# Blocks in groups of 1, 2, 2 and 3 instead of four groups of two, in a layer with attention, pooling and expert retrieval

## What was changed

- Group sizes are 1, 2, 2 and 3 blocks. Group 0 loses its split into a first and a second block, and the held tiles; the samples join group 2.
- In block 0, four slots of eight have their v row added on VectorE; in every later block still two of eight.
- With three blocks the 16 gates no longer fit their buffer (`BIG` is 4608 columns, which was 4640). In group 3 twelve are computed ahead of the merge (all 16 in the others), and the last four gate units are ordered behind the fourth merge unit, and each waits for a merge step that frees its place. Merge results stay in the gates' places instead of `xm`.
- Pool windows are taken channel group by channel group; in group 0 a second attention pass has its own PSUM and SBUF; the `pj` banks are now the halves of a third wide bank.
- The planned times are set anew: group 1 starts at batch 0.5 instead of 15.

```diff
-SIZES = (2, 2, 2, 2)
+SIZES = (1, 2, 2, 3)
-WITH = 1
+WITH = 2
-BIG = 16 * (SAMP + GN) + 32
+BIG = 36 * P
+LATE = 4
+def order(g):
+    units = list(range(UNITS))
+    if SIZES[g] > 2:
+        late = units[POS_UP - LATE:POS_UP]
+        units = units[:POS_UP - LATE] + units[POS_UP:POS_UP + LATE] + late + units[POS_UP + LATE:]
+    return units
+def first_gates(g):
+    return rank(g, POS_UP) - POS_GATE
+DVE_TURNS = [(1, 3, 5, 7) if n == 0 else (3, 7) for n in range(len(PEERS))]
+ON_DVE = [j % 8 in DVE_TURNS[n] for n in range(len(PEERS)) for j in range(N_SLOTS[n])]
 def on_dve(s):
-    return s % 4 == 3
+    return ON_DVE[s]
...
-STEPS = [[(u, 0, 1) for u in range(4)] + [(u, 1, SIZES[0]) for u in range(4)] + [(u, 0, SIZES[0]) for u in range(4, 16)]]
-STEPS += [[(u, 0, n) for u in range(16)] for n in SIZES[1:]]
+STEPS = [[(u, 0, n) for u in range(16)] for n in SIZES]
...
         self.g = g
+        self.q = 0.65 if g == 1 else 1.0
...
         if g == 1:
-            begin += 15
+            begin += 0.5
...
+def gate_area(g, c):
+    n = c if c < first_gates(g) else 2 * (c - first_gates(g)) + 1
+    return n * gate_width(g)
...
+                    if pos >= POS_GATE + first_gates(g):
+                        act.wait_ge(m_ready, g * N_UP + pos - POS_GATE - first_gates(g) + 1)
...
-                    V.tensor_tensor(xm[:, j, c0:cz], ga, gb, ALU.add).then_inc(m_ready, 1)
+                    V.tensor_tensor(ga, ga, gb, ALU.add).then_inc(m_ready, 1)
```

More of the change, by code:

```diff
@@ L1 @@
 from contextlib import ExitStack
+from itertools import accumulate
 import concourse.bass as bass
@@ L128, in __init__ @@
         self.g = g
+        self.q = 0.65 if g == 1 else 1.0
         n = SIZES[g] * P
         wide = n + (SAMP if g == WITH else 0)
-        items = [("start", 0, 3.5 if g else 0)]
+        blocks = SIZES[g] + (g == WITH)
+        turns = passes(g) + (g == 0)
+        cost = {}
         for pos in range(POS_GATE):
[L133 to L142, removed]
+            cost[pos] = n + (0 if g else X0 if pos < POS_Q else SAMP)
+        for pos in range(POS_GATE, POS_UP):
+            cost[pos] = wide + (turns * 400 / first_gates(g) if pos - POS_GATE < first_gates(g) else 0)
+        for pos in range(POS_UP, POS_OUT):
+            cost[pos] = wide
+        for pos in range(POS_OUT, POS_QRY):
+            cost[pos] = blocks * P
+        items = [("start", 0, 3.5 if g > 1 else 0)]
+        for pos in ORDER[g][:POS_QRY]:
+            if pos == POS_GATE:
+                items.append(("attention", 0, 0))
+            if pos == POS_UP:
+                items.append(("mix", wide / 2, 1.6 * self.q))
+            if pos == POS_OUT:
+                items.append(("merged", 0, 1.8 * self.q))
+            items.append((pos, cost[pos], 0))
+        items.append(("norm", 0, (1.6 + 1.2 * blocks) * self.q))
         items += [(("query", k), (wide + 32 * SIZES[g]) if g else 0, 0) for k in range(len(STEPS[g]))]
@@ L186, in attention @@
     def attention(self, i, f):
-        period = (self.place["mix"] - self.place["attention"] - 0.5) / (passes(self.g) + (self.g == 0))
-        return self.place["attention"] + 0.3 + (i + f) * period
+        at = self.place["attention"]
+        if self.g == 0:
+            return at + FIRST_ATTENTION[f][i] * (self.place[POS_GATE + 1] - self.place[POS_GATE])
+        period = (self.place["mix"] - at - 0.5) / passes(self.g)
+        return at + 0.3 + (1.0 if i == 0 and f < 0.2 else 0.0) + (i + f) * period
+FIRST_ATTENTION = {0.02: (0.0, 0.01, 1.95), 0.15: (0.1, 0.3, 2.5), 0.25: (0.2, 0.4, 2.6), 0.35: (1.0, 2.1, 3.5),
+                   0.55: (2.0, 3.4, 4.8), 0.7: (2.9, 4.95, 6.95), 0.8: (3.3, 5.3, 7.3), 0.9: (3.95, 5.95, 8.95),
+                   0.96: (4.4, 6.4, 9.4)}
 CLOCKS = [Clock(g) for g in range(GROUPS)]
@@ L242, in score_area, with gate_width @@
 def score_area(g, b, u):
[L244 to L248, removed]
+    if b < 0:
+        return 32 * P + u // 4 * P
+    if b == 2:
+        return None
+    return (16 * P if b and g == WITH else BIG - 16 * P if b or g == 0 else 0) + u * P
+def gate_width(g):
+    return SIZES[g] * P + (SAMP if g == WITH else 0)
+def gate_area(g, c):
+    n = c if c < first_gates(g) else 2 * (c - first_gates(g)) + 1
+    return n * gate_width(g)
 def scores_before(g, c):
[L253 to L256, removed]
+    a, z = gate_area(g, c), gate_area(g, c) + gate_width(g)
+    over = 0
+    for b in list(range(SIZES[g - 1])) + [-1] * (g - 1 == WITH):
+        n = SAMPLES if b < 0 else peer_of(FIRST[g - 1] + b)
         for k, (h0, h1) in enumerate(BY[n]):
@@ L505, in load_group @@
                     load_xt(g)
-                    load_unit(g, WR - 1)
-                for pos in range(WR if g else 8, POS_UP):
+                for pos in ORDER[g][(WR - 1 if g > 1 else 0) if g else 8:]:
+                    if pos == POS_OUT:
+                        load_rows(g)
                     load_unit(g, pos)
[L509 to L519, removed]
+                    if pos == POS_UP + WR - 1:
+                        load_ln1(g)
+                    if g == 0 and pos == POS_UP:
+                        load_xt(1)
+                    if g == 0 and pos == POS_OUT + N_OUT - 1:
+                        store_states()
                     if g == WITH and pos == POS_QRY + WR:
@@ new lines, in attention @@
+                k = pass0(g) + i
+                b, kv = divmod(i, 2)
+                yield t.attention(i, 0.35)
+                act.wait_ge(max_ready, k + 1)
+                for h in range(HPK):
+                    s = probs(i, g)[:, h * 256:(h + 1) * 256]
+                    nc.scalar.activation(s, s, ACT.Exp, bias=anm[:, i % 2, h:h + 1],
+                                         accum_out=aden[:, i % 2, h:h + 1])
+                nc.scalar.activation(ads[:, i % 2, :], ads[:, i % 2, :], ACT.Exp).then_inc(exp_done, 1)
@@ new lines, in attention @@
+                yield t.attention(i, 0.8)
+                act.wait_ge(pt_ready, k + 1)
+                if k:
+                    act.wait_ge(o_ready, k)
+                nc.scalar.activation(PT, wide[1][:, :], copy).then_inc(pt_evac, 1)
+                yield t.attention(i, 0.96)
+                act.wait_ge(o_ready, k + 1)
+                rows = slice(HD * kv, HD * kv + HD)
+                nc.scalar.activation(qT[rows, :, first_col(g) + b * P:first_col(g) + (b + 1) * P],
+                                     wide[0][rows, 0:512].rearrange("p (c n) -> p c n", c=4), copy)\
+                    .then_inc(o_evac, 1)
@@ L713, in sample_attention @@
             def sample_attention():
-                t = CLOCKS[0].attention(passes(0), 0.0)
-                period = CLOCKS[0].attention(1, 0.0) - CLOCKS[0].attention(0, 0.0)
-                yield t + 0.35 * period
+                n = passes(0)
+                yield CLOCKS[0].attention(n, 0.35)
                 act.wait_ge(s_max, 1)
@@ L789, in _ @@
             for g in range(GROUPS):
-                parts += [projections(g), attention(g), mix(g), norm1(g), x1_transposes(g), queries(g), scores(g)]
+                parts += [projections(g), mix(g), norm1(g), x1_transposes(g), queries(g), scores(g)]
+                parts += [attention(g, i) for i in range(passes(g))]
             interleave(*parts)
@@ L873, in projections @@
                             for c in range(DC):
-                                m = mm(out, xm[:, c, a:z], w[:, c, :], start=(c == 0), stop=(c == DC - 1))
+                                m = mm(out, x_of(g)[:, c, a:z], w[:, c, :], start=(c == 0), stop=(c == DC - 1))
                     else:
-                        c0 = lo(g, X0) if pos < POS_Q else lo(g, X0 - META) + META if pos < POS_GATE else c0_of(g)
-                        chunk(ps, w, c0, cz, 0)
-                        yield t.unit(pos) + 0.5
@@ new lines, in attention @@
+                k = pass0(g) + i
+                b, kv = divmod(i, 2)
+                rows = slice(HD * kv, HD * kv + HD)
+                yield t.attention(i, 0.02)
+                if i == 0:
+                    pe.wait_ge(proj_evac, g * PROJ + POS_GATE)
+                    if g:
+                        pe.wait_ge(sc_evac, STEP0[g])
+                elif g:
+                    pe.wait_ge(o_evac, k)
+                else:
+                    pe.wait_ge(sbias_sb, 1)
+                for c in range(HPK):
+                    m = mm(score_of(i, g)[:, c * 256:(c + 1) * 256], qT[rows, c, first_col(g) + b * P:first_col(g) + (b + 1) * P],
+                           kT[rows, b * P:b * P + 2 * P], start=True, stop=True)
@@ new lines, in attention @@
+                m.then_inc(score_ready, 1)
+                yield t.attention(i, 0.7)
+                pe.wait_ge(p_ready, k + 1)
+                if k:
+                    pe.wait_ge(pt_evac, k)
+                for half in range(2):
+                    for c in range(HPK):
+                        at = half * 512 + c * P
```

(54 more changed lines are left out.)

498 lines of the change are left out of this document (198 added, 300 removed).

## The program it belongs to

```python
def layer_step(x, ...):                       # prompt: 16 meta + 1024 tokens; samples: 8 x 4 tokens
    z = x @ w_in                              # 1024 -> pool 512 | q 512 | k 128 | v 128 | gates 2 x 1024
    pool_out = pool_mixer(p, ...)             # causal windows 2, 4, 8, 16, then a 128x128 map per group
    attn_out = attn_fn(q, k, v)               # window 128, 8 heads, 2 kv heads
    m = sigmoid(g_pool) * (pool_out @ w_up_pool) + sigmoid(g_attn) * (attn_out @ w_up_attn)
    x = layer_norm(ALPHA * x + m @ w_out, ln1_g, ln1_b)
    return layer_norm(ALPHA * x + peer(x, ...), ln2_g, ln2_b), ...

def block(xb):                                # peer: a block of 128 tokens, in float32
    q = (xb @ w_query).reshape(128, 8, 2, 128)
    sc = jnp.einsum('thcd,hcnd->thcn', q, sub_keys)
    top_s, top_i = lax.top_k(sc, 16)          # twice 16 of 128, then 16 of their 256 sums
    ...
    u = jnp.take(expert_u, idx, axis=0)       # 8 x 16 experts for each token, of 16384
    h = gelu(jnp.einsum('td,thkd->thk', xb, u))
    return jnp.einsum('thk,thkd->td', gate * h, jnp.take(expert_v, idx, axis=0))
```

## Where the time went without the edit

| | |
|---|---|
| median of three runs | 3240.29 us (3239.65 to 3245.38) |
| profiled execution: its own time | 3234.46 us |
| profiled execution: its span | 3232.5 us |
| TensorE busy | 2624.5 us (81%) |
| VectorE busy | 2402.1 us (74%) |
| GpSimd busy | 1254.9 us (39%) |
| ScalarE busy | 681.4 us (21%) |
| bytes moved | 1258.93 MB, mean 389 GB/s |
| of the chain that ended last | TensorE 36%, DMA 32%, VectorE 21% |

### One profiled run, no edit

How to read it: one execution, slowest core, us unless ns; L and a number is a source line. 1 busy time by engine, 2 the same in 40 slices (tenths; PEclk the granted TensorE clock), 3 DMA queues, 4 the chain that set the end, 5 groups by cost and what they waited for, 6 DMA issues and landing times.

```text
span 3232.5 us, 28973 instructions
## 1 busy us (share of the span) xinstructions
PE 2624.5 (81%) x7948; PEld 1460.4 (45%) x7948; DVE 2402.1 (74%) x5516; ACT 681.4 (21%) x2003; POOL 1254.9 (39%) x1060
## 2 busy tenths in 40 slices
PE   8988989899797888888788788988878867666675
PEld 6776555455354544444344354545444422222222
DVE  1236888976689889866668888966668898866666
ACT  1202223311222122321121122221121221111111
POOL 0003334443333444444343444443443444445443
PEclk9999999999899999999898999999899988888988
DMA  5359999999999999999999999999999999999997
GB/s 180 111 152 382 419 415 393 419 419 420 364 419 419 404 403 420 420 420 420 400 400 416 408 410 411 417 418 420 420 405 420 405 381 421 421 421 420 421 422 322
DMA packets 204215, 1258.93 MB, mean 389 GB/s; under 512 B 31132, under 2 KB 34796, under 8 KB 68368
## 3 DMA queue, kind: packets, MB, share of 16 engines
q0 software_dynamic: 152064, 1107.36, 83.2%
q1 hardware_dynamic: 49376, 143.85, 12.1%
q10 hardware_dynamic: 2616, 5.88, 0.5%
HBM read 1251.32 MB, written 5.79 MB: 389 GB/s over the span
## 4 chain that ended last, share of the span: by engine, by line
PE 36%; DMA 32%; DVE 21%; issue 4%; ACT 3%; DVEq 2%; POOL 0%; SPq 0%; POOLq 0%; ACTq 0%
DMA ring<-in_uv,idx 31%; PE acc L824 20%; PE pj L805 10%; DVE ring L1091 8%; DVEq L1077 2%; DVE acc_v L1101 2%; ACT diag L621 1%; PE wide L1021 1%; PE pj L979 1%; PE wide L979 1%; DVE ipart L1423 1%; DVE hw L1096 1%; DVE big L1415 1%; PE wide L912 1%; DVE big L1420 1%
## 5 line engine op out<-in xcount | busy, mean ns | idle before, releaser
L824 PE MATMUL acc<-ring,diag 128*128 128x512 f32 (+1 forms) x3168 | 1638.7, 661 | 553.2 <-ACT diag L621 549.5
L584 POOL DMA_INDIRECT ring<-in_uv,idx x1056 | 1254.7, 1188 | 1950.6 <-PE acc L824 1537.8
L1091 DVE CUSTOM_DVE_ANT_0 ring<-ring,xb 128x1024 f32<-128x1024 f32 x1056 | 1272.5, 1223 | 398.5 <-DMA ring<-in_uv,idx 395.8
L824 PEld LDWEIGHTS acc<-ring,diag 128*128 128x128 f32 (+1 forms) x3168 | 628.3, 207 | 1388.7 <-issue 1377.8
L805 PE MATMUL pj<-xm,wring 128*128 128x256 f32 (+3 forms) x2688 | 632.4, 385 | 16.6 <-DMA wring<-in_w_a 8.5
L805 PEld LDWEIGHTS pj<-xm,wring 128*128 128x128 f32 x2688 | 501.8, 192 | 182.6 <-issue 106.1
L611 ACT ACTIVATE hgelu<-hdot 128x2 f32<-128x2 f32 x528 | 107.2, 203 | 1499.6 <-DVE hdot L1091 1499.3
L621 ACT ACTIVATE diag<-ident,hw 128x128 f32<-128x128 f32 x768 | 279.4, 395 | 511.2 <-DVE hw L1096 509.4
L1101 DVE SCALAR_TENSOR_TENSOR acc_v<-ring,hw,acc_v 128x1024 f32<-128x1024 f32 x264 | 339.3, 1285 | 25.5 <-issue 0.9
L1096 DVE TENSOR_TENSOR hw<-hgelu,gate 128x2 f32<-128x2 f32 x528 | 85.0, 161 | 104.5 <-ACT hgelu L611 83.6
L1021 PE MATMUL wide<-wring,xm 128*128 128x256 f32 x448 | 103.1, 379 | 1.5 <-DVE xm L1284 1.5
(11 more groups left out here) (201 smaller groups left out, 1413.2 us busy)
## 6 DMA issues: line engine op xcount, KB each, us to landing
wring<-in_w_a SPq DMA_DIRECT2D x164, 512.0 KB, 7.9
wring<-in_w_q SPq DMA_DIRECT2D x64, 576.0 KB, 8.1
ring<-in_uv,idx POOLq DMA_INDIRECT x1056, 14.0
xm<-in_xT SPq DMA_DIRECT2D x4, 1216.0 KB, 9.5
xb<-in_x_rows SPq DMA_DIRECT2D x8, 512.0 KB, 11.4
out_y_prompt<-xb ACTq DMA_DIRECT2D x8, 512.0 KB, 8.6
att<-in_ln_g SPq DMA_DIRECT2D x4, 512.0 KB, 7.9
att<-in_ln_b SPq DMA_DIRECT2D x4, 512.0 KB, 11.2
```

The costliest lines, as they stand in the source:

```text
L584: pool.indirect_dma_start(ring[:, s % RING, :], None, uv, bass.IndirectOffsetOnAxis(ap=idx[:, n % ROWS, j:j + 1], axis=0))\
L824: k = mm(acc[0:width, c * 512:(c + 1) * 512], diag[:, r % DIAGS, 0:width], ring[:, s % RING, D + c * 512:D + (c + 1) * 512], start=(s == f ...
L1091: V.tensor_tensor_reduce(u, u, x, 1.0, 0.0, ALU.mult, ALU.add, hdot[:, k, j:j + 1])\
```

## Timing with the edit

About level: a run takes 0.2% less time than it did.

The changed kernel takes 3235.62 us (median of 12 runs, 3227.79 to 3241.2) beside 3240.7 us of the kernel before: a ratio of 0.998, 95% interval 0.9972 to 0.9988. Its profiled execution took 3227.79 us, with a span of 3226.0 us. It is about 5 us faster, where the prediction said 25. Both profiled executions were some 6 to 8 us faster than the median of their kernel (3234.46 us of 3240.7, 3227.79 of 3235.62), so they can be compared with each other.

What follows compares the result with a forecast made beforehand. TensorE bounds the time before the first gather, full DMA engines the rest, about 1,225 MB at 411 to 420 GB/s. Sum: 3240 - 53 (earlier start) + 20 (block 0) + 8 (group 3) = 3215 us, range 3175 to 3252.

Steps and rivals of the forecast that it cites:

- The earlier start: Start of the kernel: half of group 0 removed ahead of the first gather, which comes near 182 us, 53 us earlier.
- The step that missed: Group 0's 16 gate and 8 merge units save about 1.3 us each, as weights begin to limit them (31 us).
- The bytes: Whole kernel: the change leaves bytes alone, 1258.93 MB, with still four groups and four passes over the weights.
- Block 0's stage: Group 1's two blocks finished in 128 slots instead of 256; 398 us of bytes, VectorE 95% busy, packing worse: 20 us charged.
- Behind block 0: After block 0's stage, before group 3's: no charge in the sum, whose only additions are 20 and 8 us.
- retrieval "that may come later": Block 0's stage: an unsized amount subtracted from VectorE's work, leaving it 370 to 390 us busy.
- Group 3's stage: Group 3's three blocks fall in 288 slots, where TensorE is nearly full: 8 us charged.
- the charge by TensorE's sum: Group 3's stage: TensorE 216 x 2.03 + 315 = 754 of about 800 us, hence 8 us charged.
- the strongest way to a slower kernel: Block 0's stage: in-order queues wait, gathers stop some 60 us more; group 3 stalls on gate buffers: 3275 us; slower 0.18.

## Looking back

### Why the gain was forecast at 25 us and came to 5

The forecast had four terms: a first gather 53 us earlier, 20 us charged for block 0's stage, 8 us for the stage with group 3's front, nothing elsewhere. A stage runs from the issue of one gather to that of another: block 0's is slots 0 to 127, with group 1's front beside them, and group 3's is slots 384 to 671, with group 3's front. "Beyond its bytes" is how much longer a stage took than in the kernel before, less the time of its additional bytes at 412 GB/s. Two numbers for the changed kernel are those of its two profiles.

- **The earlier start** was right in kind and too small. The first gather came at 168.2 and 173.0 us in two profiles, 62 to 66 us earlier than 234.7. The step that missed was that weights would hold units of 128 columns back, so that each saves only 1.3 us: merge units of 128 columns ran at 1.85 us each, where units of 256 columns take 3.6, and TensorE waited for weights only once for long, 10.6 us at the first query unit. The start was thus no reason for the missing gain. It was worth 10 us more than its time, as 4 MB fewer were moved between the first gather and the last.
- **The bytes** are the same (1258.5 and 1258.9 MB), as said.
- **Block 0's stage**: 18 us beyond its bytes, against 20 charged. The size fits partly by luck: the charge rested on VectorE busy 370 to 390 us of 398, 95%, and it was busy 354 us of 439, 81%, while the stage moved 170 MB instead of the 165 forecast. VectorE's volume is in it: with v rows left out on VectorE, so that it was busy 32 us less, the stage fell from 439 and 441 to 426 us, while v rows left out on TensorE (busy 26 us less, at a granted clock of 0.88 instead of 0.95) gave 1 to 3 us. That half of block 0's v rows were moved to VectorE is a loss, not a help: with the share put back alone the kernel's ratio to the kernel before was 0.9958 instead of 0.998 and 0.9986, about 8 us better.
- **Behind block 0** the forecast charged nothing, and this was a failed step. It took retrieval "that may come later" off VectorE's sum and charged it nowhere. Block 1's, the choice of its experts, can't come much later: group 1 is done only near the end of block 0, so that retrieval stands in 18 planned batches instead of 34. Slots 128 to 383 took 17 us beyond their bytes. Slots 96 to 143, where that retrieval stands, took 173 us instead of 140, 13 us beyond their bytes, with VectorE busy 94% in the last third. With the lookup of block 1's expert numbers left out, 17 us of VectorE, they took 157 us, and the kernel's ratio was 0.9944.
- **Group 3's stage** is the largest miss: 8 us charged, 28 measured beyond its bytes. The failed step is the charge by TensorE's sum, "754 of about 800 us". TensorE was busy 760 us, as summed, but the stage, 857 and 862 us long, still took 857 us when TensorE was busy 30 us less and 858 when VectorE was busy 35 us less. Neither engine's busy time alone paces this stage. Nearly all of its loss lies in slots 432 to 495, and there the chain of waits goes through the attention passes: scores on TensorE, scaling on VectorE, exponentials on ScalarE, transposes on TensorE. Each queue runs in a fixed order with expert work in between; the passes came 32 to 41 us apart, where the pace of the kernel before in these slots gives 33. With two of the six left out and the other four spread, 38 us of work on three engines, those slots took 183 us instead of 212 and 214, and the stage 839. With only VectorE's and ScalarE's planned places moved later in group 3, those slots took 203 us, the stage 852 us, and the kernel's ratio was 0.9945.
- What the forecast named as the strongest way to a slower kernel was this mechanism, queues that wait for each other, but put it at block 0 with stopped gathers. It came mostly in group 3, as a lower rate, and just short of undoing the gain.

**Main cause of the measured outcome:** the first gather came 66 us earlier, and the stages behind it took about 60 us longer (both against the first profile of the changed kernel). The largest part is group 3's stage (28 us beyond its bytes), 19 us of which came back when its attention passes went from six to four; next are block 1's compressed retrieval on VectorE around the end of block 0 (12 to 16 us came back) and VectorE's volume in block 0's stage (13 to 15 us came back). Not isolated by any run: 8 us beyond the bytes in slots 672 to 1055, where blocks 6 and 7 are both retrieved behind the last front, and what is left of block 0's stage. Whether block 4's retrieval, which stands among group 3's passes, group 3's shared gate buffers or its 384-column units cost something by themselves was not tried alone either.

The Trainium skill, "TensorE: Matmul & The Clock Gate", section "Architectural detail: the array is 16× 32×32, not 1× 128×128", says that ScalarE's and VectorE's queues are strict FIFO. For VectorE the trace agrees: at 1673.0 us in the changed kernel it stood 5.24 us before the scaling of the scores, with a small product and two dots next in its order, which it then took without a wait.

### What to carry to other kernels

When work is packed into a shorter stretch beside a DMA stream, don't charge it by each engine's busy sum against the DMA time. Look for the serial chain with the most hand-overs between engines (here an attention pass, through three engines' queues, each with other work in front) and divide the stretch by the number of such chains (here six passes with room for 33 us each, against 32 to 41 us measured; this is one case and no general price); then look for work that the new order moves against a deadline (here block 1's retrieval). A queue's share shifted to relieve one engine should be tried by itself: here it cost more than it brought.

### What the runs showed of the hardware that was not expected

- Work taken off a busy engine can bring next to nothing. TensorE was busy 83% and 89% of two stages; with v rows left out it was busy 26 and 30 us less, and the stages moved by 0 to 5 us. Its granted clock fell with it, from 0.95 to 0.88 and from 0.97 to 0.94.
- The start of each attention pass pays a table load of 1.28 us on ScalarE, between a gelu and the exponentials. The Trainium skill, "ScalarE: Activation LUTs", section "What ACT_TABLE_LOAD costs", gives about 1283 ns for the load and about 2.66 us for a switch with its drain. The load agrees; the switch is shorter here, since the first exponential begins 1.29 us after the load does (1608.68 to 1609.97 us) and 1.31 us after the gelu ended.
